# A reordered step plan in a hybrid attention layer: value projection, key turns, row loads, tables and query squares

## The diff under test

`v 0` goes ahead of `sws 0`, and `gs 1` ahead of `sws 1`; the four `kp` steps move up in front of their `kt`; `rope 0` and `rope 1` go ahead of `cq_sum`. Row squares are planned from 50.0 us every 3.6 us in place of 53.0 and 3.9, and each load 5 us ahead of its square in place of 6. The rotary tables and `w_ukv` (key_rotary, own_rotary, wkv_raw) are loaded 4 us later in the plan. GpSimd adds the squares of the two query-rank tiles, so that `cq_sum` needs one matmul for each chunk in place of two.

```diff
--- before.py
+++ after.py
@@ -84,10 +84,10 @@
 
 STEPS = """
     lat 0, lat 1, lat 2, lat 3, bias, sum 0, sum 1, sum 2, sum 3, lat 4, lat 5, rstd_turn, lat 6, lat 7, lat 8, lat 9, lat 10, lat 11, lat 12,
-    lat 13, cq 0, lat 14, cq 1, lat 15, cq_sum, rope 0, rope 1, nope 0, nope 1, k 0, qlat 0, qlat 1, qs 0, qs 1, qs 2,
-    qs 3, gs 0, sws 0, v 0, sws 1, gs 1, v_turn, gs 2, swt 0, sws 2, gs 3, sws 3, swt 1, gm 0, swo 0, swo 1, swt 2, kt 0,
-    gm 1, kt 1, kp 0, gm 2, swo 2, swt 3, kt 2, kp 1, swo 3, score 0 0 0, gm 3, kt 3, score 0 1 0, kp 2, score 1 0 0,
-    score 1 0 1, turn 0 0, kp 3, score 1 1 0, score 1 1 1, turn 0 1, score 2 0 0, mul 0 0, bc 0, mul 0 1, turn 1 0,
+    lat 13, cq 0, lat 14, cq 1, lat 15, rope 0, rope 1, cq_sum, nope 0, nope 1, k 0, qlat 0, qlat 1, qs 0, qs 1, qs 2,
+    qs 3, gs 0, v 0, sws 0, gs 1, sws 1, v_turn, kp 0, gs 2, swt 0, sws 2, gs 3, sws 3, swt 1, kp 1, gm 0, swo 0, swo 1, kt 0,
+    swt 2, gm 1, kt 1, swo 2, gm 2, swt 3, kt 2, kp 2, swo 3, score 0 0 0, gm 3, kt 3, score 0 1 0, kp 3, score 1 0 0,
+    score 1 0 1, turn 0 0, score 1 1 0, score 1 1 1, turn 0 1, score 2 0 0, mul 0 0, bc 0, mul 0 1, turn 1 0,
     score 2 0 1, turn 1 1, score 2 0 2, mul 1 0, turn 1 2, score 2 1 0, score 2 1 1, score 2 1 2, turn 1 3, mul 1 2,
     bc 1, score 3 0 0, mul 1 1, mul 1 3, turn 2 0, turn 2 1, score 3 0 1, score 3 0 2, turn 2 2, mul 2 0, score 3 0 3,
     turn 2 3, score 3 1 0, mul 2 2, mul 2 1, score 3 1 1, score 3 1 2, turn 2 4, score 3 1 3, turn 2 5, mul 2 4, mul 2 3,
@@ -131,7 +131,7 @@
 W_TURN = [sum(W_SLOT[m] == W_SLOT[n] for m in range(n)) for n in range(len(W_TILES))]
 
 
-PE_US = {"bias": 0.4, "sum": 0.25, "lat": 2.2, "rstd_turn": 0.45, "cq": 2.6, "k": 5.2, "v": 5.2, "cq_sum": 1.5, "qs": 2.6, "v_turn": 0.45,
+PE_US = {"bias": 0.4, "sum": 0.25, "lat": 2.2, "rstd_turn": 0.45, "cq": 2.6, "k": 5.2, "v": 5.2, "cq_sum": 0.9, "qs": 2.6, "v_turn": 0.45,
          "rope": 1.3, "nope": 1.3, "sws": 0.9, "qlat": 0.7, "gs": 2.6, "gm": 2.6, "swt": 0.45, "swo": 0.65, "kt": 0.45,
          "kp": 0.45, "score": 1.1, "turn": 0.45, "mul": 0.65, "bc": 0.25, "uv": 0.65, "y": 0.65, "e": 1.3, "h_turn": 0.45,
          "z": 0.65}
@@ -141,7 +141,7 @@
 AFTER = {
     "bias": [(16.0, "bias_load"), (1.5, "bias_store"), (0.5, "bias_copy")],
     "lat": [(0.2, "lat_copy"), (1.2, "lat_sum"), (2.6, "latent_square")],
-    "cq": [(0, "cq_high"), (0.9, "cq_low")],
+    "cq": [(0, "cq_high"), (0.8, "cq_add"), (0.9, "cq_low")],
     "cq_sum": [(0.0, "q_mean"), (0.5, "q_rstd"), (2.5, "q_scale")],
     "k": [(0.0, "kw_high"), (0.9, "kw_low")],
     "v": [(0, "v_copy")],
@@ -173,7 +173,7 @@
 LOADED_EARLIER = {("out", Y_LAST[0]): 10.0}
 EARLIER = {("out", Y_LAST[0]): 2.0, "proj": 3.0, "k": 0.0, "uq_nope": 2, "gate": 2, "gm": -1, "out": -1, "qs": 3, "cq": 1, "v": -1.5}
 
-ROW_FIRST, ROW_EVERY = 53.0, 3.9
+ROW_FIRST, ROW_EVERY = 50.0, 3.6
 KEYS = [(2.0, "block_norms"), (6.5, "latent_scale"), (8.7, "key_rope"), (9.6, "v_high")]
 
 V_LOW = [3.5, 1.5, 22, 34.5]
@@ -278,7 +278,7 @@
         add(start["lat", 3] + 1 + half, "lat_low", half)
     for r in range(NT - SLOTS):
         time = ROW_FIRST + ROW_EVERY * r
-        add(time - 6, "load_row", r)
+        add(time - 5, "load_row", r)
         add(time, "row_square", r)
         if r % (BT - 1) == BT - 2:
             for late, part in KEYS:
@@ -286,7 +286,7 @@
     add(start["qlat", 0] - 9, "wkv_high")
     add(start["qlat", 0] - 7, "wkv_low")
     add(end["lat", NT - 1], "mask")
-    add(start["cq", 1] - 8, "load_constants")
+    add(start["cq", 1] - 4, "load_constants")
     done = end["mul", SLOTS - 1, 2 * SLOTS - 1]
     add(start["score", 2, 0, 0] + 1, "load_gains")
     add(start["y", Y_LAST[0], 0, 0], "load_own")
...
@@ -718,6 +718,11 @@
 
                 pool.wait_ge(*banks.full(("lat", NT - 1)))
                 pool.dma_start(k_rot_lo[ROPE:ROPE + SLOTS, :], a["mask"]).then_inc(mask_here, 16)
+
+            def cq_add(_):
+
+                pool.wait_ge(cq_squared, 2 * QT)
+                nc.gpsimd.tensor_tensor(cq_sq[:, 0], cq_sq[:, 0], cq_sq[:, 1], ALU.add).then_inc(cq_added, 1)
 
             def q_rstd():
                 pool.wait_ge(*banks.free(("cq_sum",)))
@@ -798,7 +803,7 @@
             pool.dma_start(q_rot_hi[ROPE:ROPE + SLOTS, :, :, :], a["slot_of"]).then_inc(mask_here, 16)
             pool.dma_start(sink[:, :], a["sinks"]).then_inc(sink_here, 16)
             pool.dma_start(lead[:, :], a["lead"]).then_inc(sink_here, 16)
-            run({"own_rstd": own_rstd, "mask": mask, "q_rstd": q_rstd, "block_norms": block_norms,
+            run({"own_rstd": own_rstd, "mask": mask, "cq_add": lambda j: cq_add(j) if j == QT - 1 else None, "q_rstd": q_rstd, "block_norms": block_norms,
                  "key_rope": key_rope, "win_normalise": win_normalise, "inv_wide": widen_inverse,
                  "y_rstd": lambda t: token_rstd(t, y_squared, 2 * t + 2, eps, y_rstd_done),
                  "e_rstd": lambda t: token_rstd(2 + t, e_squared, 2 * t + 2, eps4, e_rstd_done)})
@@ -1457,12 +1462,11 @@
 
                 step = ("cq_sum",)
                 pe.wait_ge(consts_set, 4)
-                pe.wait_ge(cq_squared, 2 * QT)
+                pe.wait_ge(cq_added, 1)
                 begin(step)
                 for s in range(SLOTS):
-                    for j in range(QT):
-                        ins = nc.tensor.matmul(banks[step][:, s:s + 1], cq_sq[:, j, s].rearrange("p b q -> p (b q)"),
-                                               ones[:, 0:1], start=(j == 0), stop=(j == QT - 1))
+                    ins = nc.tensor.matmul(banks[step][:, s:s + 1], cq_sq[:, 0, s].rearrange("p b q -> p (b q)"),
+                                           ones[:, 0:1], start=True, stop=True)
                 ins.then_inc(banks.full_sem(step), 1)
 
             def up(*item):
```

More of the change, by code:

```diff
@@ L505, in layer @@
          rstd_s_done, rstd_wide_done, u_scaled, u_hi_done, u_lo_done, w_hi_done, w_lo_done, wkv_hi_done,
-         wkv_lo_done, cq_squared, cq_hi_done, q_rms_done, q_factor_done,
+         wkv_lo_done, cq_squared, cq_added, cq_hi_done, q_rms_done, q_factor_done,
          kw_hi_done, vw_hi_done, q_win_hi_done, gate_tanh_done, rope_step, rope_hi_done, nope_hi_done, qlat_hi_done) = \
@@ L511, in layer @@
                 "latent_squared", "x_squared", "x_tree", "x_summed", "sum_read", "row_squared", "rstd_s_done", "rstd_wide_done", "u_scaled", "u_hi_done",
-                "u_lo_done", "w_hi_done", "w_lo_done", "wkv_hi_done", "wkv_lo_done", "cq_squared",
+                "u_lo_done", "w_hi_done", "w_lo_done", "wkv_hi_done", "wkv_lo_done", "cq_squared", "cq_added",
                 "cq_hi_done", "q_rms_done", "q_factor_done", "kw_hi_done", "vw_hi_done",
```

## What the kernel has to compute

```python
u = rms_norm(x, pre_norm)
cq, ckv, kr, g_mla, q_s, k_s, v_s, g_swa = split(u @ w_in)      # 256 128 64 512 512 128 128 512
# group A: latent attention, 4 heads, block-causal by chunks of 64
q = rms_norm(cq) @ w_uq                  # per head 128 plain + 64 rotary
kv = rms_norm(ckv) @ w_ukv               # per head 128 key + 128 value
o_mla = softmax(mask((q_nope @ k_nope + rope(q_pe) @ rope(kr)) * scale)) @ v * silu(g_mla)
# group B: window of 2 chunks, 8 heads on 2 key heads, sink, relative bias
o_swa = softmax(q_s @ k_s / 8 + bias, sink) @ v_s * silu(g_swa)
h = x + rms_norm(concat(o_mla, o_swa) @ w_out, post_norm)
return h + sigmoid(h @ ple_gate) * rms_norm(p @ ple_proj, ple_norm)
```

## Baseline

| what | number |
|---|---|
| three timed runs | 258.3, 247.1, 256.25 us (median 256.25) |
| the profiled execution | 244.82 us, span 243.0 us on its slowest core, 237.3 on its fastest |
| TensorE busy | 226.5 us, 93% of the span |
| VectorE, ScalarE, GpSimd busy | 174.8, 156.4, 48.8 us |
| 48 to 60 us | TensorE busy 9.80 of 12, granted clock 0.86 |
| 84 to 96 us | TensorE busy 7.72 of 12, granted clock 0.89 |
| 96 to 108 us | TensorE busy 12.00 of 12, granted clock 0.82 |
| 120 to 132, 132 to 144 us | VectorE busy 11.32, 11.53 of 12; TensorE 10.38, 10.78 |
| all TensorE waits from 60 to 160 us | 7.3 us, of which 4.3 ahead of line 1518 (`sws 0`) |

### Its profile

How to read it: one execution, slowest core, us unless ns; L and a number is a source line. 1 busy time by engine, 2 the same in 40 slices (tenths; PEclk the granted TensorE clock), 3 DMA queues, 4 the chain that set the end, 5 groups by cost and what they waited for, 6 DMA issues and landing times.

```text
span 243.0 us, 3988 instructions; the slowest of 8 cores (237.3 to 243.0 us)
## 1 busy us (share of the span) xinstructions
PE 226.5 (93%) x1432; PEld 207.0 (85%) x1432; DVE 174.8 (72%) x289; ACT 156.4 (64%) x339; POOL 48.8 (20%) x76
## 2 busy tenths in 40 slices
PE   6799999969999966999978999999999999999994
PEld 6699999969989965899967978898889888888883
DVE  0276599347598956766999997788775868799444
ACT  3667759269899486479894577575777553576121
POOL 5001100000239064932652000000000003140000
PEclk9799999988999996799999999999999999999999
DMA  5999699992555959474200970000271377581013
GB/s 116 296 337 280 106 340 276 354 322 90 178 220 180 319 188 321 121 183 162 90 0 0 197 282 0 3 0 1 86 303 45 104 233 225 140 301 40 0 58 117
DMA packets 17100, 40.20 MB, mean 165 GB/s; under 512 B 1936, under 2 KB 7968, under 8 KB 17076
## 3 DMA queue, kind: packets, MB, share of 16 engines
q1 hardware_dynamic: 16312, 39.00, 50.3%
q10 hardware_dynamic: 576, 0.79, 1.2%
q0 software_dynamic: 192, 0.14, 0.4%
HBM read 38.49 MB, written 1.44 MB: 164 GB/s over the span
## 4 chain that ended last, share of the span: by engine, by line
PE 73%; DVE 9%; DMA 9%; issue 5%; ACT 3%; SPq 0%; DVEq 0%
PE bank L1394 17%; PE bank L1395 17%; PE bank L1396 17%; PE bank L1418 8%; DMA x_raw<-in_xt 6%; PE bank L1431 4%; PE bank L1571 4%; DMA xs_raw<-in_xt 3%; PE bank L1496 2%; PE bank L1560 2%; PE bank L1559 2%; DVE w_lo L1055 1%; DVE bank L1256 1%; DVE wt_lo L1055 1%; DVE k_lo L1055 1%
## 5 line engine op out<-in xcount | busy, mean ns | idle before, releaser
L1394 PE MATMUL bank<-u_hi,w_hi 128*128 128x256 f32 (+1 forms) x128 | 39.8, 311 | 1.0 <-DVE w_lo L1055 1.0
L1395 PE MATMUL bank<-u_lo,w_hi 128*128 128x256 f32 (+1 forms) x128 | 39.2, 306 | 0.0
L1396 PE MATMUL bank<-u_hi,w_lo 128*128 128x256 f32 (+1 forms) x128 | 39.0, 305 | 0.0
L1394 PEld LDWEIGHTS bank<-u_hi,w_hi 128*128 128x128 f32 x128 | 25.5, 200 | 2.4 <-DVE w_lo L1055 1.5
L809 ACT ACTIVATE w_hi<-w_raw 128x1024 fp32r<-128x1024 f32 x26 | 27.0, 1051 | 0.0
L1055 DVE TENSOR_TENSOR w_lo<-w_raw,w_hi 128x1024 fp32r<-128x1024 f32 x20 | 26.5, 1336 | 0.6 <-ACT w_hi L809 0.5
L1395 PEld LDWEIGHTS bank<-u_lo,w_hi 128*128 128x128 f32 x128 | 25.4, 199 | 0.8
L1396 PEld LDWEIGHTS bank<-u_hi,w_lo 128*128 128x128 f32 x128 | 25.3, 198 | 0.9
L1431 PE MATMUL bank<-w_lat,x_hi 128*128 128x384 f32 x64 | 20.6, 381 | 2.2 <-DVE x_lo L1055 2.2
L809 ACT ACTIVATE wt_hi<-bank 128x512 fp32r<-128x512 f32 x18 | 10.6, 595 | 11.6 <-PE bank L1571 11.6
L1055 DVE TENSOR_TENSOR wt_lo<-bank,wt_hi 128x512 fp32r<-128x512 f32 x18 | 12.4, 689 | 5.1 <-ACT wt_hi L809 4.8
(11 more groups left out here) (258 smaller groups left out, 676.6 us busy)
## 6 DMA issues: line engine op xcount, KB each, us to landing
w_raw<-in_w_tiles SPq DMA_DIRECT2D x29, 512.0 KB, 5.5
x_raw<-in_xt SPq DMA_DIRECT2D x12, 512.0 KB, 8.2
rows<-in_x_rows SPq DMA_DIRECT2D x12, 512.0 KB, 5.5
xs_raw<-in_xt SPq DMA_DIRECT2D x3, 512.0 KB, 9.7
w_more_raw<-in_w_tiles SPq DMA_DIRECT2D x3, 512.0 KB, 4.5
w_spare_raw<-in_w_tiles SPq DMA_DIRECT2D x2, 512.0 KB, 3.3
x_own<-in_x_own SPq DMA_DIRECT2D x1, 1024.0 KB, 6.6
w_end_raw<-in_w_tiles SPq DMA_DIRECT2D x2, 512.0 KB, 6.3
```

The costliest lines, as they stand in the source:

```text
L1394: nc.tensor.matmul(out, w_h, v_h, start=(first and i == 0), stop=False)
L1395: nc.tensor.matmul(out, w_h, v_l, start=False, stop=False)
L1396: ins = nc.tensor.matmul(out, w_l, v_h, start=False, stop=(last and i == len(triples) - 1))
```

## Expected

TensorE, busy 93% of the span, was taken as the bound. Gains of 3 (hole), 2 (clock) and 0.8 us (query sums), less 1 on VectorE, made about 5 us; forecast 245.5 us, 238 to 253 in 8 of 10 cases.

## Timing with the edit

The kernel now needs 2.2% more time.

The changed kernel took 255.94 us in the median of four runs (252.23 to 266.94), beside 251.68 us for the kernel before (four runs, 246.61 to 258.3). The ratio is 1.0218, 95% interval 1.0174 to 1.0262: slower, where 245.5 us (238 to 253) had been predicted. Some executions have a die whose cores show a granted clock near 0.87; the ratios leave these out, and where too few others were left for a ratio, the mean span of the cores on the undisturbed dies is given in its place, with that of the kernel before on the same chip. For the changed kernel that mean is 248.4 us, over nine dies; for the kernel before, in its profiled execution, it is 240.4.

What follows compares the result with a forecast made beforehand.

Steps and rivals of the forecast that it cites:

- TensorE's hole ahead of the first window scores: 4.28 us wait for the last window query's low part; value projection in front to win 3 us, 2 more from clock.
- should let the weight's high part through sooner: ScalarE: rows planned 3 to 6 us earlier free the value projection's weights sooner; the hole's 3 us gain depends on it.
- The rival that the prediction named: ScalarE's fixed order: six late rows, 2 us apiece, hold up weights; 12 us lost, 263 us; slower by over 2%: 0.09.
- the 5 us of the prediction: Value projection ahead of the window scores: 3 of the hole's 4.3 us, plus 2 of 2.4 us for the clock.
- VectorE takes perhaps 1 us back: VectorE, full from 120 to 144 us, was to take back perhaps 1 us of the gain.
- The query sums: Halving the query sums' matmuls was to save 0.8 of 1.84 us, GpSimd's add hidden by the rotary steps in front.
- The tables behind x: Loading tables later might shave the 2.2 us wait for the x tile at 49 us; counted as nothing.

## Review

### Why the prediction was wrong

The prediction was a gain of about 5 us, from TensorE's hole ahead of the first window scores; the kernel became 2.2% slower.

**The main cause is the row squares and row loads planned forward.** With that part alone put back as before, the changed kernel took 1.0016 of the time before (0.9966 to 1.0066) in place of 1.0218 (1.0174 to 1.0262). Put alone on the kernel before, it made it slower, 1.0106 (1.0027 to 1.0184). The step of the prediction that failed is that rows planned 3 to 6 us earlier "should let the weight's high part through sooner". The opposite happened: in the mean of the eight cores ScalarE began the high part of the value projection's weights at 92.8 us in place of 87.7, and at 86.1 with the rows put back. A row planned earlier doesn't land earlier: the first landed at 57.8 us in the kernel before, at 59.5 in the changed one, and at 57.6 with the rows alone moved forward. ScalarE goes through its list in order, and it stood on rows for 6.1 us in the mean of the eight cores, against 2.1 before and 2.4 with the rows put back. The first such wait, 1.6 to 3.3 us on each core, now lies ahead of the high part of the second query-rank tile. In the kernel before that part ran about 0.3 us ahead of the first row, on all eight cores; in the changed kernel about 3.1 us behind its start. So TensorE stood 2.6 us ahead of the rotary queries, and went on at half clock (on the slowest core 0.21 us from one matmul of 256 columns to the next, up to 68.4 us, and 0.12 after that). The Trainium skill's page "TensorE: Matmul & The Clock Gate", part 1, "Architectural detail", has ScalarE's queue as strictly first in, first out; the trace agrees, since the weight's high part at 62.04 us followed the row, though its tile had landed by 56.41. The same skill's page "DMA: Bandwidth & Descriptors", "Queues, rings and completion order", says that each DMA engine takes the descriptors of a ring in order; the row's 13.27 us behind tables and tiles, beside a median of 6.0 for all twelve rows, agree with it.

Where the time went, in the mean of eight cores: with the rows put back TensorE ended 8.0 us earlier (237.2 us for 245.3). Of these, 3.5 us lie between the first query-rank projection and the first key projection, around the wait for the rotary queries, and 2.3 between that and the window scores, where TensorE waited 2.2 us for the weights of a gate and of the value projection, and 0.2 with the rows put back. The rest, 0.7 us ahead of them and 1.5 behind, isn't explained.

**The rival that the prediction named was this one.** It had rows that come late ahead of weights in ScalarE's order, and put them at 12 us for six rows, 2 us each. What was measured is about 4 us more standing on ScalarE (6.1 less 2.1) and, between the changed kernel and the same with its rows put back, about 8 us less by the undisturbed cores (248.4 to 240.6, in separate runs). The mechanism was right; giving it a small chance was the mistake. It was set aside on the hope in the sentence before it, and not on a row: the kernel before already showed a row with 3.41 us of standing, which said that rows were planned too early, not too late.

**The value projection in front fills the hole, as predicted, but the end doesn't come earlier.** With the rows put back, the turn of the window values came at 99.0 us in place of 104.2, the 5 us of the prediction. The prediction made this gain depend on rows moved forward; it came without them, with a wait of 0.2 us for the projection's weights. The first scores of group A, the latent attention, came at 132.3 in place of 131.4. Where they went: the window scores now start 2.4 us later (94.4 for 92.0), and from there to the first scores of group A it took 37.9 us, before 39.4, although TensorE had some 6 us less to do in it (31.9 us busy on one core against 37.8 before). VectorE had the same 32 us to do in both. So TensorE isn't the limit in that stretch. The second step that failed is "VectorE takes perhaps 1 us back": the chain over VectorE, ScalarE and GpSimd took back all 5. With the value projection in front alone, on the kernel before, undisturbed cores took 243.3 us against 240.6: slower, since it waited about 2 us for its own weights and put the window scores off by 5.4 us. That VectorE alone sets the length is argued from its busy time and the chain; no run took its work away. The stretch was 36.8 to 39.4 us in eight of the nine kernels, but it isn't fixed: with the window scores first again and the rows forward it was 42.3 us, on two cores.

**The rotary key turns weren't priced at all.** The first, right behind the turn of the window values, takes the bank that VectorE still has to read: a 3.02 us wait, and half clock behind it (0.21 us from one matmul of 256 columns to the next). But this costs little: with another bank for it the wait was gone, other waits of 0.7 and 2.1 us came in its place, the stretch from the turn of the window values to the first scores fell by 1.5 us (34.0 to 32.5), and the ratio was 1.0274 (1.0087 to 1.046), not shown to be better than the change as it stands. With all four turns put back the undisturbed cores took 247.3 us against 240.3, and with the rows alone put back TensorE still waited 2.7 us ahead of the first turn and 3.1 ahead of the third, in the time of before.

**The query sums** were right in size: 0.95 us for 1.84. With the rotary queries in front, the high and low parts of the second query-rank tile no longer hide behind the sums; with the rows put back TensorE still stood 0.8 us there on five cores of eight. The tables behind x weren't tried by themselves; with the rows put back and the tables still behind x, the first row landed 0.6 us later than before.

### What to carry to other kernels

When an engine with a fixed order is seen standing on a load, ask whether the load's use is planned too early: here, moving use and load forward together only moved the standing ahead of more urgent work. Look at when the transfer lands behind all that is queued ahead of it, and keep the parts that TensorE needs next ahead of it in the list. And before a hole of TensorE is filled, see what the work ahead of which it stood goes on to feed: here the window scores were followed, some 38 us later and over three other engines, by the first scores of group A, so that what fills the hole also puts them off.

### What the runs showed that was not expected

A wait taken away on its own moved on: the bank's 3.02 us came back as 0.74 us on GpSimd and 2.12 us on VectorE, 4 and 12 us later. A 512 KB row took 13.27 us from issue to landing when it was queued behind tables, x tiles and weights, where the median row took 6.0 us; the first row of the kernel before took 15.1 us in the mean of eight cores, so its load was as slow before the change. And two parts that each made the kernel before slower by themselves, the rows (244.5 us on undisturbed cores against 240.6) and the value projection in front (243.3 against 240.6), don't simply add: with the rows put back, the value projection in front together with the rest of the change cost nothing (240.6 against 240.3).
